# One raw up strip instead of two in every second feed-forward group

## The chip, the cores and the metric

The kernel runs on 8 cores of one Trainium2 chip, the same program on each. A time is the device time in microseconds (us) of the slowest core, the median of some runs. Every core computes 64 of the 512 tokens, and loads all weights for itself.

The engines of a core are named as the profile names them: PE multiplies matrices (PEld is its loading of the stationary operand), ACT, DVE and POOL work on whole tiles, SP issues most of the DMAs. Each takes its instructions in the written order and waits on semaphores.

## The reference

One decoder layer: a mixture of three attentions, a cross-attention into 256 memory tokens, and a gated feed-forward part, each followed by a layer norm. Only the last part matters here:

```python
def conv_glu_ffn(x, w_up, conv_w, conv_b, w_down):
    u = x @ w_up                                  # (512, 1024) @ (1024, 5632)
    u = lax.conv_general_dilated(u, conv_w, ...) + conv_b     # causal, depthwise, width 3
    g, val = jnp.split(u, 2, axis=-1)
    return (jax.nn.gelu(g) * val) @ w_down        # (512, 2816) @ (2816, 1024)
...
x = layer_norm(ALPHA * x + conv_glu_ffn(x, w_up[l], conv_w[l], conv_b[l], w_down[l]), ln3_g[l], ln3_b[l])
```

Everything is float32.

## The kernel before

The weights come as 130 *strips* of 128 x 1024 floats (512 KB), in one fixed order, through a ring of 21 slots that SP fills: a load waits until the strip that held its slot before is done with. The feed-forward part has 11 *groups*. Group i multiplies four up strips, `up(i, 0)` to `up(i, 3)`, into 512 columns (256 of the gate, 256 of the value) for the core's 66 rows (64 tokens and 2 before them). From group 3 on it also multiplies two down strips, of the group three before it (`DOWN_LAG`).

A float32 product is made in one of two ways.

- *Split*: ACT rounds the strip to the short type fp32r (`round_strip`, L1099, the high part `w_hi`), DVE subtracts that from the strip (`split_low`, L1424, the low part `w_lo`), and PE adds three products: high by high, high by low, low by high (L1022, six matmuls a strip). Tiles `w_hi`, `w_hi_more` and `w_hi_last` together hold eight such parts, so a strip is rounded once the split strip eight places before it has been multiplied (`LATE_PARTS`, `round_ahead`, `split_ahead`). Its ring slot is free when its low part is made.
- *Raw* (native): PE multiplies the strip as it lies in the ring by the unrounded activations (`up_native`, L1006, two matmuls a strip, which the trace shows as four). ACT and DVE do nothing for it. Its slot is free when PE is done.

`NATIVE_QUARTERS` says which strips of a group are raw: `up(i, 0)` and `up(i, 2)` in every group.

After the four strips of group i, ACT copies the result out (`keep_up`, L1335). PE turns it, in the next group after that group's second strip (`turn_up(i)`, L1033). ACT makes the first tap of the convolution (L1344), DVE the other two (`gates` and `values`, both through L1742 and L1746), ACT the gelu (L1353), DVE the product (`gate`, L1754), ACT its high part (`gate_high`, L1357) and DVE its low part (`gate_low`, L1759). Then the down strips can use it (L1048, L1052 and L1054).

The order is written out by hand, one loop over the groups for each engine. In group i ACT does: `gate_high(i-2)`, first taps of the gate half of group i-1, the rounding behind `up(i, 1)`, first taps of the value half, the rounding behind `up(i, 2)` (none where it is raw), `keep_up(i)`, the rounding behind `up(i, 3)`, the gelu of i-1, and the roundings behind the two down strips. DVE does: `gate_low(i-2)`, the low part behind `up(i, 1)`, `gates(i-1)`, the low part behind `up(i, 2)`, `values(i-1)`, the low part behind `up(i, 3)`, `gate(i-1)`, the low parts behind the down strips.

The start and the end differ. ACT rounds eight strips ahead of group 0, loads another function table (L1325), and enters its loop. In group 0 it also copies the residual out of two banks of PSUM that PE has turned there (L1385, after the rounding behind `up(0, 3)`). `turn_up(0)` writes into these banks, so PE waits for that copy. In group 10 PE has the down strips of groups 7 to 10 left: `down(18)` and `down(19)` need `gate_low(9)`, `down(20)` and `down(21)` need `gate_low(10)`, and the last layer norm follows on DVE.

Of the kernel before, what the change touches and what calls it, by code (L numbers as in the profile page):

```python
# [91 lines left out]
UNIT_AT = {unit: u for u, unit in enumerate(UNITS)}  # L92


NATIVE_QUARTERS = (0, 2)


def is_native(kind, n):

    return kind == "up" and n % 4 in NATIVE_QUARTERS  # L100


SPLIT_UNITS = [u for u, (kind, n) in enumerate(UNITS) if kind != "mk" and not is_native(kind, n)]
N_SPLIT = len(SPLIT_UNITS)
SPLIT_OF = {u: n for n, u in enumerate(SPLIT_UNITS)}
# [172 lines left out]
def build_layer(nc, stream, x_window, x_query, mem_rows, mem_cols, params, tables, last_norm, gate_sums, out):  # L278
# [8 lines left out]
    with ctx:  # L287
# [225 lines left out]
        def part(hi, n):  # L513

            p = PART_AT[n]
            for first, high, low in [(SCORED_PARTS, w_hi_last, w_lo_last), (PARTS, w_hi_more, w_lo_more),
                                     (0, w_hi, w_lo)]:
                if p >= first:
                    return (high if hi else low)[:, p - first, :]
# [5 lines left out]
        def parts_wait(engine, n):  # L525

            by_vector = low_by_vector(n)
            count = sum(1 for m in range(n + 1) if low_by_vector(m) == by_vector)
            engine.wait_ge(part_lo_vec if by_vector else part_lo_pool, count)
# [101 lines left out]
        def _(pe):  # L631
# [368 lines left out]
            def up_native(i, q):  # L1000

                u = UNIT_AT["up", 4 * i + q]
                pe.wait_ge(slot_loaded[SLOT[u]], 16 * LOADS[u])
                for k in (2 * q, 2 * q + 1):
                    cs = slice((k % 2) * 512, (k % 2 + 1) * 512)
                    mm = pe.matmul(ps[0:NQ, UP_BANKS[i % 2], :], x1[:, k, :], slot(u)[:, cs], start=(k == 0),  # L1006
                                   stop=(k == KT - 1))
                mm.then_inc(direct_used, 1)

            def up(i, q):  # L1010
                if is_native("up", q):
                    up_native(i, q)
                    return
                n = SPLIT_OF[UNIT_AT["up", 4 * i + q]]
                hi, lo = part(True, n), part(False, n)
                parts_wait(pe, n)
                for k in (2 * q, 2 * q + 1):
                    cs = slice((k % 2) * 512, (k % 2 + 1) * 512)
                    for t, (x, w) in enumerate([(in_hi, hi), (in_hi, lo), (in_lo, hi)]):
                        if i == 0 and k == 2 * q and t == 2:  # L1020
                            pe.wait_ge(in_lo_done[1], q + 1)
                        mm = pe.matmul(ps[0:NQ, UP_BANKS[i % 2], :], x[:, k, :], w[:, cs],  # L1022
                                       start=(k == 0 and t == 0), stop=(k == KT - 1 and t == 2))
                mm.then_inc(split_used, 1)
# [33 lines left out]
            for i in range(GROUPS):  # L1058
                for q in range(4):
                    if q == 0 and i >= 2:  # L1060
                        pe.wait_ge(up_evac, i - 1)
                    if i == 0:
                        pe.wait_ge(in_hi_done[1], q + 1)
                    up(i, q)
                    if q == 1 and i >= 1:
                        turn_up(i - 1)
                if i == 0:

                    for k in range(KT):
                        mm = pe.transpose(ps[0:OWN, RES_BANKS[k // 4], (k % 4) * P:(k % 4 + 1) * P],  # L1070
                                          x1[:, k, HALO:NQ], ident[:, :])
                    mm.then_inc(res_turned, 1)
                if i >= DOWN_LAG:
                    for j in range(2):
                        down(2 * (i - DOWN_LAG) + j).then_inc(split_used, 1)
# [9 lines left out]
        def _(act):  # L1085
# [274 lines left out]
            def round_ahead(kind, j):  # L1360

                if is_native(kind, j):
                    return
                n = SPLIT_OF[UNIT_AT[kind, j]] + LATE_PARTS
                if n < N_SPLIT:
                    round_strip(n)
# [576 lines left out]
```

## Time and profile before

| | before |
|---|---|
| time, median of 3 runs | 355.29 us (355.07 to 355.43) |
| the profiled execution's own time | 354.62 us |
| its span on the slowest core (core 3) | 352.7 us |
| spans of the eight cores | 350.8 to 352.7 us |
| PE busy | 331.5 us (94%) |
| DVE busy | 218.2 us (62%) |
| ACT busy | 186.2 us (53%) |

The span runs from the first to the last instruction; about 1.9 us of the profiled execution lie around it. The feed-forward part begins at 248.6 us and its last matmul ends at 345.5 us. All times in rows are microseconds from the start of the span on the core named, core 3 where none is.

### The profile page before, as it was taken

The numbers are of one execution on the slowest core, as the hardware profiler recorded it, in microseconds if no ns is written. First come the engines' busy times: TensorE is split into PE (matmuls) and PEld (weight loads), VectorE is DVE, ScalarE is ACT, GpSimd is POOL, SyncE is SP. The second block draws the span as 40 slices with busy tenths as digits, with TensorE's granted clock in tenths as the row PEclk, the third lists the DMA queues.
The fourth block names the chain that finished last, engine by engine and source line by source line (L and its number), as shares of the span: only waits on it lengthen the run. The fifth ranks groups of instructions, "written<-read, shape, count | busy, mean of one in ns | idle before, by whom it ended". The sixth has DMA issues, their size and how long they took to land.

```text
span 352.7 us, 4845 instructions; the slowest of 8 cores (350.8 to 352.7 us)
## 1 busy us (share of the span) xinstructions
PE 331.5 (94%) x1725; PEld 229.8 (65%) x1725; DVE 218.2 (62%) x426; ACT 186.2 (53%) x339; POOL 75.8 (21%) x39
## 2 busy tenths in 40 slices
PE   5999999999999999979699999799989999999991
PEld 4777877666677677547459999777534555555550
DVE  3741433667585475796702247674987787778876
ACT  4633413854444353737115558451886777777770
POOL 0049605340000000387501325190000000000000
PEclk9699999999999999998899999899999999999998
DMA  7999954692000313579984691999699999998001
GB/s 200 308 291 345 328 185 174 207 288 104 0 0 2 119 61 119 165 228 302 326 293 139 222 322 45 333 249 315 194 324 313 333 342 341 308 323 311 3 0 30
DMA packets 21094, 74.87 MB, mean 212 GB/s; under 512 B 2373, under 2 KB 2501, under 8 KB 20685
## 3 DMA queue, kind: packets, MB, share of 16 engines
q1 hardware_dynamic: 20618, 71.40, 62.9%
q10 hardware_dynamic: 453, 3.17, 2.9%
q8 instruction: 13, 0.21, 0.2%
q14 instruction: 10, 0.08, 0.1%
HBM read 74.29 MB, written 0.27 MB: 211 GB/s over the span
## 4 chain that ended last, share of the span: by engine, by line
PE 80%; DVE 10%; ACT 4%; issue 3%; DMA 2%; SPq 0%; DVEq 0%; ACTq 0%
PE ps L662 13%; PE ps L723 12%; PE ps L680 12%; PE ps L1006 9%; PE ps L1022 8%; PE ps L890 4%; PE ps L755 4%; PE ps L789 3%; PE ps L950 2%; DVE w_lo L1424 2%; PE ps L934 2%; PE ps L901 2%; PE ps L1054 2%; PE ps L1048 2%; PE ps L770 2%
## 5 line engine op out<-in xcount | busy, mean ns | idle before, releaser
L1099 ACT ACTIVATE w_hi<-ring 128x1024 fp32r<-128x1024 f32 x49 | 50.9, 1054 | 34.6 <-PE ps L662 13.3
L1424 DVE TENSOR_TENSOR w_lo<-ring,w_hi 128x1024 fp32r<-128x1024 f32 x33 | 48.1, 1475 | 8.6 <-ACT w_hi L1099 8.6
L598 POOL TENSOR_TENSOR w_lo<-ring,w_hi 128x1024 fp32r<-128x1024 f32 x16 | 43.0, 2704 | 32.9 <-ACT w_hi L1099 32.9
L662 PE MATMUL ps<-x_hi,w_hi 128*128 128x512 f32 x64 | 27.3, 426 | 2.9 <-DVE x_lo L1442 2.9
L598 POOL TENSOR_TENSOR w_lo_more<-ring,w_hi_more 128x1024 fp32r<-128x1024 f32 x4 | 10.1, 2517 | 85.2 <-ACT w_hi_more L1099 85.2
L1176 ACT ACTIVATE prob_rows<-prob_rows,neg_max 66x512 f32<-66x512 f32 x20 | 14.4, 722 | 23.2 <-DVE neg_max L1546 23.2
L1006 PE MATMUL ps<-ring,tab_rows 128*66 128x512 f32 x56 | 26.4, 593 | 0.0
L662 PE MATMUL ps<-x_lo,w_hi 128*128 128x512 f32 x64 | 26.2, 409 | 0.0
L662 PE MATMUL ps<-x_hi,w_lo 128*128 128x512 f32 x64 | 25.9, 405 | 0.0
L680 PE MATMUL ps<-w_hi,x_hi 128*128 128x512 f32 x64 | 25.9, 405 | 0.0
L680 PE MATMUL ps<-w_hi,x_lo 128*128 128x512 f32 x64 | 24.9, 390 | 0.0
L680 PE MATMUL ps<-w_lo,x_hi 128*128 128x512 f32 x64 | 24.9, 390 | 0.0
L1424 DVE TENSOR_TENSOR w_lo_more<-ring,w_hi_more 128x1024 fp32r<-128x1024 f32 x12 | 15.7, 1316 | 10.8 <-ACT w_hi_more L1099 10.8
L1475 DVE TENSOR_TENSOR k_lo<-ps,k_hi 128x512 fp32r<-128x512 f32 x8 | 5.5, 692 | 26.9 <-ACT k_hi L1105 26.9
L1546 DVE CUSTOM_DVE_ANT_0 prob_rows<-ps,bias_rows 66x512 f32<-66x512 f32 x20 | 13.4, 683 | 11.7 <-issue 10.4
L1344 ACT ACTIVATE bias_rows<-ps,cols 128x64 f32<-128x64 f32 x44 | 15.3, 402 | 9.6 <-PE ps L1033 9.5
L662 PEld LDWEIGHTS ps<-x_hi,w_hi 128*128 128x128 f32 x64 | 12.7, 198 | 9.6 <-issue 3.1
L1099 ACT ACTIVATE w_hi_more<-ring 128x1024 fp32r<-128x1024 f32 x16 | 16.5, 1048 | 0.0
L680 PEld LDWEIGHTS ps<-w_hi,x_hi 128*128 128x128 f32 x64 | 12.0, 188 | 5.3 <-issue 2.9
L662 PEld LDWEIGHTS ps<-x_hi,w_lo 128*128 128x128 f32 x64 | 12.7, 199 | 2.9
L662 PEld LDWEIGHTS ps<-x_lo,w_hi 128*128 128x128 f32 x64 | 12.7, 199 | 2.5
L680 PEld LDWEIGHTS ps<-w_hi,x_lo 128*128 128x128 f32 x64 | 12.0, 188 | 2.6
(249 smaller groups left out, 774.4 us busy)
## 6 DMA issues: line engine op xcount, KB each, us to landing
ring<-stream SPq DMA_DIRECT2D x97, 512.0 KB, 10.3
extra<-stream SPq DMA_DIRECT2D x18, 512.0 KB, 10.6
forget_rows<-stream SPq DMA_DIRECT2D x7, 512.0 KB, 11.5
prob_rows<-stream SPq DMA_DIRECT2D x6, 512.0 KB, 10.8
x_raw<-x_window SPq DMA_DIRECT2D x8, 256.0 KB, 6.7
ring<-stream SPq DMA_DIRECT2D x4, 256.0 KB, 7.0
mem_t<-mem_cols ACTq DMA_DIRECT2D x1, 1024.0 KB, 10.7
mem_tok<-mem_rows ACTq DMA_DIRECT2D x1, 1024.0 KB, 14.9
```

What stands on the lines that cost most here:

```text
L598: pool.tensor_tensor(part(False, n), slot(u), part(True, n).bitcast(F32), ALU.subtract).then_inc(part_lo_pool, 1)
L662: mm = pe.matmul(ps[:, bank, :], w[:, rows], x[:, k, :], start=(k == 0 and t == 0), stop=(k == KT - 1 and t == 2))
L680: mm = pe.matmul(ps[:, tok, :], x[:, 2 * q + k, ts], w[:, cs], start=(q == 0 and k == 0 and t == 0), stop=(q == 3 and k == 1 and t == 2))
L723: mm = pe.matmul(ps[0:NQ, banks[h], :], x[:, n, :], w[:, cs], start=(n == 0 and t == 0), stop=(n == KT - 1 and t == 2))
L755: mm = pe.matmul(ps[0:NQ, S_BANK[m], :], q[rows, kt, :], k[rows, kt, :], start=(t == 0), stop=(t == 2))
L890: mm = pe.matmul(ps[:, MEMQ_BANKS[j % 2], h * NQ:h * NQ + WIDE], slot(u)[:, c:c + P], act_flat[:, f * NQ:f * NQ + WIDE], start=(k == 0), s ...
L1006: mm = pe.matmul(ps[0:NQ, UP_BANKS[i % 2], :], x1[:, k, :], slot(u)[:, cs], start=(k == 0), stop=(k == KT - 1))
L1022: mm = pe.matmul(ps[0:NQ, UP_BANKS[i % 2], :], x[:, k, :], w[:, cs], start=(k == 0 and t == 0), stop=(k == KT - 1 and t == 2))
L1099: act.activation(part(True, n), slot(u), ACT.Copy).then_inc(part_hi, 1)
L1176: act.activation(row, row, ACT.Exp, bias=neg_max[:, m:m + 1], scale=-1.0, accum_out=den[:, m:m + 1]).then_inc(exp_done, 1)
L1344: ins = act.activation(conv[:, i % 2, j, :], ps[:, UP_T_BANKS[g][i % 2], j % 2 * NQ + HALO:(j % 2 + 1) * NQ], ACT.Identity, bias=col(COL_C ...
L1424: vec.tensor_tensor(part(False, n), slot(u), part(True, n).bitcast(F32), ALU.subtract)\
```

## The change

The raw strips become a table of two entries, taken by turns: even groups (0, 2, 4, 6, 8, 10) multiply only `up(i, 0)` raw, odd groups still `up(i, 0)` and `up(i, 2)`. So in six groups `up(i, 2)` is split.

```diff
-NATIVE_QUARTERS = (0, 2)
+NATIVE_QUARTERS = [(0,), (0, 2)]
 
 
 def is_native(kind, n):
 
-    return kind == "up" and n % 4 in NATIVE_QUARTERS
+    return kind == "up" and n % 4 in NATIVE_QUARTERS[n // 4 % 2]
...
             def up(i, q):
-                if is_native("up", q):
+                if is_native("up", 4 * i + q):
```

Each of the six strips gets a rounding on ACT, a low part on DVE and six matmuls of L1022 on PE in place of two of L1006. Because the roundings go eight split strips ahead, what each of them handles moves too: the eight that lie ahead of group 0 reach to group 2 now, and to group 3 before. The order of the loads does not change; the slots that they go into do.

On ACT, from the table load on, into group 0 (L1335 is `keep_up(0)`, L1385 the residual's copies), before:

```order
L1325 ACT_TABLE_LOAD
L1328 DMA mem_tok<-last_norm 64x2048
L1099 ACTIVATE w_hi<-forget_rows 128x1024
L1335 ACTIVATE tab_rows<-ps,cols 66x512
L1099 ACTIVATE w_hi<-extra 128x1024
L1385 ACTIVATE mem_t<-ps 64x512 x2
```

and now:

```order
L1325 ACT_TABLE_LOAD
L1328 DMA mem_tok<-last_norm 64x2048
L1099 ACTIVATE w_hi<-prob_rows 128x1024
L1099 ACTIVATE w_hi<-forget_rows 128x1024
L1335 ACTIVATE tab_rows<-ps,cols 66x512
L1099 ACTIVATE w_hi_more<-forget_rows 128x1024
L1385 ACTIVATE mem_t<-ps 64x512 x2
```

A third rounding stands between the table load and the residual's copies.

On DVE in group 10 (L1742 and L1746 are `gates(9)` and then `values(9)`, L1754 is `gate(9)`, the last L1759 `gate_low(9)`), before:

```order
L1759 TENSOR_TENSOR gated<-bias_rows,gated 128x2x64
L1424 TENSOR_TENSOR w_lo_more<-ring,w_hi_more 128x1024
L1742 SCALAR_TENSOR_TENSOR bias_rows<-ps,cols,bias_rows 128x64 x2
L1746 SCALAR_TENSOR_TENSOR bias_rows<-ps,cols,bias_rows 128x64 x2
L1742 SCALAR_TENSOR_TENSOR bias_rows<-ps,cols,bias_rows 128x64 x2
L1746 SCALAR_TENSOR_TENSOR bias_rows<-ps,cols,bias_rows 128x64 x2
L1424 TENSOR_TENSOR w_lo_more<-ring,w_hi_more 128x1024
L1754 TENSOR_TENSOR bias_rows<-bias_rows 128x128
L1759 TENSOR_TENSOR gated<-bias_rows,gated 128x2x64
```

and now:

```order
L1759 TENSOR_TENSOR gated<-bias_rows,gated 128x2x64
L1424 TENSOR_TENSOR w_lo<-ring,w_hi 128x1024
L1742 SCALAR_TENSOR_TENSOR bias_rows<-ps,cols,bias_rows 128x64 x2
L1746 SCALAR_TENSOR_TENSOR bias_rows<-ps,cols,bias_rows 128x64 x2
L1424 TENSOR_TENSOR w_lo<-extra,w_hi 128x1024
L1742 SCALAR_TENSOR_TENSOR bias_rows<-ps,cols,bias_rows 128x64 x2
L1746 SCALAR_TENSOR_TENSOR bias_rows<-ps,cols,bias_rows 128x64 x2
L1424 TENSOR_TENSOR w_lo<-ring,w_hi 128x1024
L1754 TENSOR_TENSOR bias_rows<-bias_rows 128x128
L1759 TENSOR_TENSOR gated<-bias_rows,gated 128x2x64
```

A low part stands between the two halves of the convolution, as in every even group.

## Rows read from the trace of the kernel before

**Rows 1.** The chain that ended last, shares of the span by engine.

```profile
PE 80%; DVE 10%; ACT 4%; issue 3%; DMA 2%; SPq 0%; DVEq 0%; ACTq 0%
```

**Rows 2.** The same chain, group 4: start, us, engine, tile, line, count.

```profile
279.02 1.72 PE ps L1006 x4
280.74 1.40 PE ps L1022 x6
```

**Rows 3.** Busy us in stretches, groups 4 and 10: columns in the first line.

```profile
core 3: us, PE busy (x) PEld busy (x) DVE busy (x) ACT busy (x) POOL busy (x), PEclk, DMA share, GB/s
278.90:287.20 8.30, 8.30 (x34) 4.25 (x33) 6.63 (x15) 6.13 (x12) 0.00 (x0) 1.00 0.98 335
328.80:337.00 8.20, 8.20 (x33) 4.23 (x32) 6.67 (x14) 6.03 (x11) 0.00 (x0) 1.00 0.00 0
```

**Rows 4.** Timeline of ACT, group 0: start, us, instruction [idle before <-releaser].

```profile
257.48 1.06 ACT L1099 ACTIVATE w_hi<-forget_rows 128x1024 fp32r<-128x1024 f32 x1
258.45 0.67 ACT L1335 ACTIVATE tab_rows<-ps,cols 66x512 f32<-66x512 f32 x1
259.02 1.04 ACT L1099 ACTIVATE w_hi<-extra 128x1024 fp32r<-128x1024 f32 x1
259.96 1.06 ACT L1385 ACTIVATE mem_t<-ps 64x512 f32<-64x512 f32 x2
```

**Rows 5.** Timeline of PE, groups 0 and 1.

```profile
251.73 1.88 PE L1006 MATMUL ps<-ring,tab_rows 128*66 128x512 f32 x4
...
258.58 0.39 PE L1022 MATMUL ps<-w_hi_more,in_lo 128*66 128x512 f32 x1
260.69 0.44 PE L1033 MATMUL ps<-ident,tab_rows 66*128 66x66 f32 x4 [1.72 <-ACT mem_t L1385]
```

**Rows 6.** Timeline of DVE, low parts of the second to fourth split strip.

```profile
250.73 1.22 DVE L1424 TENSOR_TENSOR w_lo<-ring,w_hi 128x1024 fp32r<-128x1024 f32 x1
251.86 2.35 DVE L1424 TENSOR_TENSOR w_lo_more<-ring,w_hi_more 128x1024 fp32r<-128x1024 f32 x2
```

**Rows 7.** Timeline of DVE, group 10.

```profile
334.12 1.23 DVE L1424 TENSOR_TENSOR w_lo_more<-ring,w_hi_more 128x1024 fp32r<-128x1024 f32 x1 [1.39 <-ACT w_hi_more L1099]
...
337.16 1.23 DVE L1424 TENSOR_TENSOR w_lo_more<-ring,w_hi_more 128x1024 fp32r<-128x1024 f32 x1 [0.28 <-ACT w_hi_more L1099]
338.30 0.28 DVE L1754 TENSOR_TENSOR bias_rows<-bias_rows 128x128 f32<-128x128 f32 x1
338.96 0.29 DVE L1759 TENSOR_TENSOR gated<-bias_rows,gated 128x128 fp32r<-128x128 f32 x1 [0.38 <-ACT gated L1357]
```

**Rows 8.** Timeline of PE around `down(18)`.

```profile
339.08 0.40 PE L1054 MATMUL ps<-w_lo,gated 128*64 128x512 f32 x1
339.40 0.65 PE L1052 MATMUL ps<-w_hi,gated 128*64 128x512 f32 x2
```

**Rows 9.** Timeline of PE, an earlier wait, core 3.

```profile
222.46 0.72 PE L934 MATMUL ps<-forget_rows,mem_tok 128*128 128x132 f32 x4 [2.13 <-DVE gated L1692]
```

**Rows 10.** Stretches behind that wait, core 0, then core 3; the last behind rows 5's.

```profile
core 0: us, PE busy (x) PEld busy (x) DVE busy (x) ACT busy (x) POOL busy (x), PEclk, DMA share, GB/s
222.20:224.00 1.80, 1.80 (x17) 1.80 (x18) 0.63 (x4) 0.56 (x2) 0.00 (x0) 1.00 1.14 330
224.00:228.00 4.00, 4.00 (x36) 4.00 (x36) 3.06 (x7) 3.12 (x7) 1.31 (x1) 1.00 0.90 253
...
222.20:224.00 1.80, 1.54 (x14) 1.55 (x14) 0.90 (x4) 0.28 (x1) 0.00 (x0) 0.92 1.03 405
224.00:228.00 4.00, 4.00 (x23) 4.00 (x23) 1.91 (x6) 2.18 (x6) 0.00 (x0) 0.61 1.01 311
...
261.30:264.70 3.40, 3.40 (x12) 1.51 (x11) 1.88 (x6) 2.54 (x6) 0.00 (x0) 1.00 1.04 296
```

**Rows 11.** Spans of the slowest two cores, and their clocks.

```profile
core 3: 352.7 us, clock 0.972
core 4: 352.2 us, clock 0.972
```

**Rows 12.** Timeline of SP: the last loads of strips.

```profile
306.43 3.54 SPq L549 DMA_DIRECT2D ring<-stream  x3
```

**Rows 13.** DMA issues of the page: count, size, median us to landing.

```profile
ring<-stream SPq DMA_DIRECT2D x97, 512.0 KB, 10.3
```

## The prediction

> **What bounds the kernel now.** I read the chain of waits first: 80% of it is PE [rows 1], so what PE does not have to do is worth time wherever PE is not held up by another engine. Then the stretches of the feed-forward part: from group 4 on PE is busy for the whole of a group, 8.30 of 8.30 us, while DVE has 6.63 and ACT 6.13 [rows 3]. In these groups PE alone sets the pace. Last the timelines where the engines meet, at the start and at the end of the part, because there PE does wait: 1.72 us in group 1 for ACT's copy of the residual [rows 5], and in group 10 for DVE's low part of the gate, whose end at 339.25 us lets `down(18)` start at 339.40, some 0.1 us later than PE alone would have (one matmul began at 339.08, and they follow each other every 0.23 us) [rows 7, 8]. So a gain on PE counts between these two places and not ahead of the first, and more work for ACT or DVE counts at the two places and not between.
>
> **PE.** A raw strip takes 1.72 us on the chain and a split one 1.40 [rows 2]: 0.32 us saved for each of six, 1.92 in all. The one in group 0 lies ahead of the first wait, so it brings nothing but a longer wait. Five are left, in groups 2, 4, 6, 8 and 10: -1.60 us.
>
> The rows can be set beside a rule. The Trainium skill (FP8 and Floating Point Precision, TensorE Precision Notes) counts four passes for a true float32 product. By passes alone, four against the three products of a split strip, a quarter of 1.72 us would go, 0.43 a strip and 2.15 for five, and the time below would come out 0.55 us lower. The rows show 0.32, since the six matmuls take more than passes alone, and I go by them.
>
> **The start.** ACT runs without a pause through the rounding, `keep_up(0)`, the next rounding and the copies of the residual [rows 4], and PE begins its turn 0.73 us after the first copy starts (259.96 to 260.69) [rows 4, 5]. The change puts one more rounding ahead of the copies. From the start of a rounding to the start of what follows it is 0.94 us (259.02 to 259.96), so PE is let go at 261.63: +0.94 us. Nothing hides it, since ACT has no idle time there; the upper bound is a rounding's full 1.06 [rows 4], and there is no lower one below 0.94 for the same reason.
>
> PE comes to that wait hardly earlier. Its strip `up(0, 2)` is now split and needs the second low part, which DVE ends at 251.95 (250.73 + 1.22) [rows 6], while PE would start it at 251.73 [rows 5]: 0.22 of the 0.32 us are lost, and PE arrives at about 258.87 in place of 258.97 (258.58 + 0.39). The third low part ends at 253.08 (251.86 + 1.22), before PE needs it. So the wait grows from 1.72 to some 2.8 us.
>
> **The clock behind that wait.** What such a wait does to PE's clock is the dearest term, and the trace shows it only for other lengths. On core 3 a wait of 2.13 us [rows 9] was followed by a granted clock of 0.92 over 1.8 us and 0.61 over 4 us, that is a stretch at the lower of the two levels (1.2 instead of 2.4 GHz); it cost 0.08 x 1.8 + 0.39 x 4 = 1.70 us of full clock [rows 10]. Five of the eight cores show such a fall there (1, 3, 4, 5, 6), and three the same wait and a clock of 1.00, as core 0 [rows 10]. The wait of 1.72 us in group 1 was followed by 1.00 on all eight, as on core 3 [rows 10]. So 1.7 us are too short, 2.1 us are enough on five cores of eight, and 2.8 us should be enough on most: I take three in four for a single core, and nearly certainly some of those with the longest spans. The price lies between 0 (no fall) and 1.70 us. PE is full behind the wait, so a fall there costs close to all of it; I take 1.5, since a little of the low stretch can fall into the wait itself.
>
> The Trainium skill (TensorE: Matmul & The Clock Gate, What's actually happening) says that the monitor which sets the clock runs free of the program, so that the same work finds it at different points; five cores of eight with one and the same wait agree with that. Another section of that page (HAM oscillation) gives a rule of thumb on idle gaps by which a gap of this size would do no harm; that is the first rival below, and the five cores speak against the rule.
>
> The time is the slowest core's. Core 3 is 0.5 us ahead of the next [rows 11]. If it keeps its clock (one in four) and core 4 or another loses it, the total is some 0.5 us less; with a few cores close together I take off 0.2 us.
>
> **Between the two places.** In an even group DVE gets one low part more: 1.13 us from start to start (250.73 to 251.86) [rows 6], 6.63 + 1.13 = 7.76 of the 7.98 us that the group then takes (8.30 - 0.32). ACT gets 0.94: 7.07 of 7.98. Both stay below PE. DVE's extra work stands ahead of `values` and delays `gate` by about a microsecond, but the down strips of a group come three groups later, so nobody waits. Parts are rounded eight split strips ahead, which is 1.8 groups now and was 2. I cost this at nothing; if that cover were gone it is the third rival. The loads are the same bytes in the same order, the last three are issued by 310 us [rows 12] and land some 10.3 us after issue [rows 13], well ahead of group 10; a converted strip frees its slot earlier than a raw one. Nothing.
>
> **The end.** Up to group 10 PE is ahead by 0.94 - 4 x 0.32 = -0.34 us (the fifth strip comes later in that group), and DVE with it. Then DVE's way to `gate_low(9)` has one low part more, +1.13. In its place goes DVE's pause of 0.28 us before the low part at 337.16 [rows 7], because ACT has rounded that strip by then. So `gate_low(9)` and `down(18)` come at -0.34 + 1.13 - 0.28 = +0.5 us against before, where PE would have been at 0.94 - 1.60 = -0.66. This costs 1.16 us; PE then waits 1.3 us before `down(18)`, and all that follows, the last gate and the layer norm, follows `gate_low(9)`. The lower bound is 0 (the chain hides its extra low part), the upper 1.44 (the pause does not go).
>
> **Sum**, against the profiled execution's 354.62 us: +0.94 (start) - 1.60 (five strips) + 1.16 (end) + 1.5 (clock) - 0.2 (not always the slowest core) = +1.8, 356.4 us. The median of the runs is 0.67 us above the profiled execution, so I forecast 357.1 us, with a range of its own of 356.5 to 357.6.
>
> **Rivals.**
> - *The clock stays up.* All else as above: +0.94 - 1.60 + 1.16 = +0.5, 355.8 us. For it: the 1.72 us wait and three cores of eight at 2.13. Against it: eight cores would have to keep it, or at least all those with the longest spans, with a wait half as long again.
> - *Only PE counts.* The wait at the start is filled otherwise and the end hides its low part: 6 x -0.32 = -1.92, 353.4 us, faster; it decides if ACT's copy is not what PE waits for, or if DVE gains what it lacks in group 10. For it: PE is 80% of the chain. Against: rows 4 and 5 name the copy, and 0.1 us of slack at `down(18)` is none.
> - *DVE becomes the bound of the even groups.* If its pause of 1.39 us for ACT's rounding at the head of a group [rows 7] stays, an even group takes 6.63 + 1.13 + 1.39 = 9.15 us in place of 7.98, +1.2 in groups 4, 6 and 8, +3.5 on the forecast: 360.6 us. It decides only once DVE's lag eats the lead of eight strips, 1.8 groups of 8 us. The pause is a wait for PE's turn and shrinks as DVE gets later, which speaks against it.
>
> **How the numbers follow.** Forecast 0.70, first rival 0.19, second (with halves of it, such as no cost at the end) 0.07, third 0.04. A measurement of this kernel can tell about 0.2%, 0.7 us, from no change: up to 356.0 is the same. The first rival is the same, the second faster, the forecast and the third slower: slower 0.74, same 0.19, faster 0.07. The range leaves out the second and third rivals and the lower edge of the first: 355.4 (0.4 below the first rival) to 357.8 (the forecast with a clock price of 1.70, the upper bound of the end and no 0.2 taken off would be 357.8).
>
> **What would show it.** On the timeline of PE, the wait before L1033 in group 1 near 2.8 us, named for ACT's residual copy; a granted clock below 1.00 in the 3 to 4 us behind it on most cores; groups 4 and 6 about 8.0 us long with PE full; a wait of about 1.3 us before `down(18)`, for DVE. The forecast is wrong if the clock behind the first wait is 1.00 on the cores with the longest spans, if that wait has not grown, or if PE waits for parts within groups 2 to 9.

## The result, and the profile after

The changed kernel takes 357.70 us (median of 4 runs, 357.00 to 358.08), the kernel before 355.36 us in the same comparison. The ratio is 1.0064, with a 95% interval of 1.0047 to 1.0082: it is slower by 2.3 us. The profiled execution took 357.0 us, and its slowest core is core 5. Some executions of any of these kernels take 3% longer or more, with a lower clock on some of the cores; all medians, ratios and spans below leave them out, as well as two cores of the one trace that shows it.

The chain that ended last, by engine (shares of the span), answers to [rows 1]: PE has gone from 80 to 78% and DVE from 10 to 12.

```profile
PE 78%; DVE 12%; ACT 4%; issue 3%; DMA 2%; SPq 0%; DVEq 0%; ACTq 0%
```

The spans of the cores lay between 350.8 and 352.7 us before; three of the eight now:

```profile
core 0: 354.9 us, clock 0.972
...
core 2: 351.7 us, clock 0.975
...
core 5: 355.2 us, clock 0.965
```

The part that the change touches begins 247 to 249 us into a span, and what lies ahead of it differs between cores. So I read the part alone: on the timeline of PE, from the start of its first up matmul to the end of its last down matmul. These rows are of the slowest core, core 5: start, us, instruction, and in brackets the idle time ahead of it and what ended that.

```profile
249.37 1.93 PE L1006 MATMUL ps<-ring,tab_rows 128*66 128x512 f32 x4
...
252.87 0.41 PE L1022 MATMUL ps<-w_hi,in_hi 128*66 128x512 f32 x1 [0.19 <-DVE w_lo L1424]
...
259.41 0.39 PE L1022 MATMUL ps<-w_hi_more,in_lo 128*66 128x512 f32 x1
262.41 0.67 PE L1033 MATMUL ps<-ident,tab_rows 66*128 66x66 f32 x4 [2.62 <-ACT mem_t L1385]
...
341.91 0.64 PE L1052 MATMUL ps<-w_hi,gated 128*64 128x512 f32 x2 [1.06 <-DVE gated L1759]
...
347.61 0.39 PE L1054 MATMUL ps<-w_lo,gated 128*64 128x512 f32 x1
```

The part takes 348.00 - 249.37 = 98.6 us; it took 96.9 on every core before. The wait in group 1 is 2.62 us, where [rows 5] has 1.72, and a wait of 1.06 us stands before `down(18)`, where [rows 8] has none to speak of. Between these two places no wait is left. The wait of 0.2 us before `down(20)`, for the last `gate_low`, was there before; core 3 of the kernel before:

```profile
342.53 0.65 PE L1052 MATMUL ps<-w_hi_more,gated 128*64 128x512 f32 x2 [0.17 <-DVE gated L1759]
```

Read on all eight cores, the part of the changed kernel falls into three kinds:

| cores | the part, us | PE's clock behind the wait in group 1 |
|---|---|---|
| all eight, before | 96.8 to 96.9 | 1.00 |
| 2, 6 | 97.15 | 1.00 |
| 1, 3, 4, 5, 7 | 98.6 to 98.8 | one low stretch |
| 0 | 100.1 | two low stretches, one right behind the other |

The busy time of each engine in stretches shows the clock (columns: us, PE, PEld, DVE, ACT and POOL busy with counts, granted clock, share of DMA, GB/s); core 2, then core 5, then core 0:

```profile
260.40:264.00 3.60, 3.59 (x15) 1.80 (x16) 2.08 (x4) 2.59 (x7) 0.00 (x0) 1.00 1.01 305
...
262.00:265.40 3.40, 2.99 (x7) 1.20 (x8) 1.64 (x2) 2.98 (x7) 0.00 (x0) 0.50 0.93 265
280.00:288.00 8.00, 8.00 (x35) 4.55 (x34) 7.22 (x15) 6.77 (x13) 0.00 (x0) 1.00 1.03 358
...
260.00:263.40 3.40, 2.77 (x7) 1.20 (x8) 1.64 (x3) 3.02 (x8) 0.00 (x0) 0.51 0.98 271
263.40:266.80 3.40, 3.40 (x8) 1.52 (x7) 2.38 (x9) 0.17 (x1) 0.00 (x0) 0.50 0.97 312
266.80:270.00 3.20, 3.20 (x12) 1.44 (x11) 1.16 (x2) 1.83 (x3) 0.00 (x0) 0.99 1.03 333
```

A granted clock of 0.50 is the lower level, 1.2 GHz. On core 5 it cost 98.6 - 97.15 = 1.45 us, on core 0 100.1 - 97.15 = 2.95 us. The same matmul shows both levels on core 0's timeline: in the low stretch one begins 0.43 us after the other, behind it 0.24.

```profile
264.94 0.63 PE L1022 MATMUL ps<-w_lo_last,in_hi 128*66 128x512 f32 x1
265.37 0.63 PE L1022 MATMUL ps<-w_hi_last,in_lo 128*66 128x512 f32 x1
...
268.93 0.40 PE L1022 MATMUL ps<-w_lo_last,in_hi 128*66 128x512 f32 x1
269.17 0.39 PE L1022 MATMUL ps<-w_hi_last,in_lo 128*66 128x512 f32 x1
```

The row of group 4 (280.00:288.00) answers to [rows 3]: PE is still busy for all of it, DVE and ACT have come nearer, 7.22 and 6.77 of 8.00 us. So the trace already has the four terms of the prediction in it: a longer wait at the start, shorter groups, a new wait at the end, and the clock. The experiments take them apart.

### The profile page after: what moved, and what is told of

Read it like the earlier page. It is cut to its first block, busy times and chain, and to the rows that moved or that the text cites. A ratio compares the mean times of both kernels' runs of the same rounds, so it can differ in the third digit from the quotient of the medians.

```text
span 355.2 us, 4893 instructions; the slowest of 8 cores (351.7 to 355.2 us)
## 1 busy us (share of the span) xinstructions
PE 331.4 (93%) x1737; PEld 231.9 (65%) x1737; DVE 224.4 (63%) x432; ACT 191.6 (54%) x345; POOL 75.7 (21%) x39
## 4 chain that ended last, share of the span: by engine, by line
PE 78%; DVE 12%; ACT 4%; issue 3%; DMA 2%; SPq 0%; DVEq 0%; ACTq 0%
PE ps L662 13%; PE ps L723 12%; PE ps L680 12%; PE ps L1022 9%; PE ps L1006 7%; PE ps L890 4%; PE ps L755 4%; DVE w_lo L1424 3%; PE ps L789 3%; PE ps L950 2%; PE ps L934 2%; PE ps L901 2%; PE ps L1054 2%; DMA x_raw<-x_window 2%; PE ps L1048 2%
## 5 line engine op out<-in xcount | busy, mean ns | idle before, releaser
L1099 ACT ACTIVATE w_hi<-ring 128x1024 fp32r<-128x1024 f32 x54 | 56.4, 1056 | 34.8 <-PE ps L662 14.8
L1424 DVE TENSOR_TENSOR w_lo<-ring,w_hi 128x1024 fp32r<-128x1024 f32 x38 | 54.2, 1437 | 9.2 <-ACT w_hi L1099 9.1
L1006 PE MATMUL ps<-ring,tab_rows 128*66 128x512 f32 x40 | 18.9, 594 | 0.0
L1424 DVE TENSOR_TENSOR w_lo_more<-ring,w_hi_more 128x1024 fp32r<-128x1024 f32 x9 | 12.0, 1339 | 5.6 <-ACT w_hi_more L1099 5.6
L1424 DVE TENSOR_TENSOR w_lo_last<-ring,w_hi_last 128x1024 fp32r<-128x1024 f32 x10 | 12.1, 1222 | 5.3 <-ACT w_hi_last L1099 5.3
L1022 PE MATMUL ps<-w_hi,in_hi 128*66 128x512 f32 x32 | 15.1, 473 | 0.2 <-DVE w_lo L1424 0.2
L1099 ACT ACTIVATE w_hi_last<-ring 128x1024 fp32r<-128x1024 f32 x14 | 14.5, 1049 | 0.4 <-PE ps L950 0.4
```

What stands on the lines that cost most here:

```text
L1099: act.activation(part(True, n), slot(u), ACT.Copy).then_inc(part_hi, 1)
L1424: vec.tensor_tensor(part(False, n), slot(u), part(True, n).bitcast(F32), ALU.subtract)\
```

## The experiments

Against the prediction's own theory (the two ends cost nearly what the strips bring, and the clock makes the kernel slower) stand two others: the loss is in the length of the longer waits, whatever the clock does, or it lies within the groups, as DVE becomes their bound. "The part" is always the stretch read above.

### One end of the change at a time

Three kernels change the list of the groups with one raw strip: without group 0, without group 10, and without both. The first reads as follows; the other two differ in the tuple, `(0, 2, 4, 6, 8)` and `(2, 4, 6, 8)`.

```diff
-NATIVE_QUARTERS = [(0,), (0, 2)]
+SPLIT_MORE = (2, 4, 6, 8, 10,)
+NATIVE_QUARTERS = [(0,) if i in SPLIT_MORE else (0, 2) for i in range(GROUPS)]
...
-    return kind == "up" and n % 4 in NATIVE_QUARTERS[n // 4 % 2]
+    return kind == "up" and n % 4 in NATIVE_QUARTERS[n // 4]
```

> Group 0 keeps its two raw strips; groups 2, 4, 6, 8 and 10 have one. Theory 1 (the loss stands at the start, where a third rounding delays ACT's residual copies and the longer wait lowers the clock, and at the end, where DVE has one low part more ahead of the last gates): the start is as in the kernel before, the wait in group 1 is 1.7 us again and the clock behind it 1.00 on every core; five strips give 5 x 0.32 = 1.6 us, the end takes some 1.0 back: 354.8 us, 0.6 below the kernel before. Theory 2 (the loss is spread over the even groups, whose extra rounding and low part hold PE up): one strip of six less, so most of the loss stays: 357.3 us. Theory 3 (a split strip is not cheaper on PE): above 355.4 us.

> Group 10 keeps its two raw strips; groups 0, 2, 4, 6 and 8 have one. Theory 1: the start is as in the changed kernel (a wait of 2.6 us, a lowered clock behind it on most cores), the wait before down(18) falls from 1.06 us to below 0.2; one strip's gain goes (0.32) and the end's delay too (1.0): 0.7 below the changed kernel, 357.0 us. Theory 2: 0.3 to 0.4 below the changed kernel, one sixth of the loss, with the wait before down(18) unchanged.

> Only groups 2, 4, 6 and 8 have one raw strip; groups 0 and 10 are as in the kernel before. Theory 1: both losses go, four strips give 4 x 0.32 = 1.3 us: 354.0 us, and the stretch from the first up matmul to the last matmul, 96.9 us before, is 95.6 on every core. Theory 2: four of six even groups still pay, so slower than the kernel before, 356.9 us. Theory 3: 355.4 or above.

| one raw strip in groups | median us | ratio, 95% interval | wait in group 1 | wait before `down(18)` | the part |
|---|---|---|---|---|---|
| 0, 2, 4, 6, 8, 10 (the change) | 357.70 | 1.0064, 1.0047 to 1.0082 | 2.6 | 1.06 | 97.15, or 98.6 to 100.1 |
| 2, 4, 6, 8, 10 | 354.46 | 0.9969, 0.9945 to 0.9994 | 1.7 | 1.06 | 96.2 |
| 0, 2, 4, 6, 8 | 356.75 | 1.0041, 1.0009 to 1.0072 | 2.6 | none | 96.4, or 99.3 to 99.4 |
| 2, 4, 6, 8 | 353.84 | 0.9956, 0.9931 to 0.9982 | 1.7 | none | 95.45 |

PE's waits in the part, without group 0, on core 3 (what is waited for: us in total, times, the longest; of the two for `gated`, the 1.1 stands before `down(18)` and the other before `down(20)`):

```profile
PE ps L1034 <- ACT mem_t L1386: 1.7, 1, 1.7
PE ps L1053 <- DVE gated L1760: 1.2, 2, 1.1
```

The same without group 10, on core 1; the 0.2 us left for `gated` stand before `down(20)`:

```profile
PE ps L1034 <- ACT mem_t L1386: 2.6, 1, 2.6
...
PE ps L1053 <- DVE gated L1760: 0.2, 1, 0.2
```

And the stretches behind that wait of 2.6 us, the same kernel and core:

```profile
260.70:264.10 3.40, 2.78 (x7) 1.20 (x8) 1.62 (x3) 3.03 (x7) 0.00 (x0) 0.50 0.93 295
264.10:267.50 3.40, 3.40 (x8) 1.53 (x7) 2.37 (x9) 0.16 (x1) 0.00 (x0) 0.50 1.00 298
267.50:271.00 3.50, 3.50 (x17) 1.67 (x15) 1.43 (x2) 1.84 (x4) 0.00 (x0) 1.00 1.00 363
```

Each end works by itself. Group 0's strip makes the wait in group 1 and with it the falls of the clock: without it the clock is 1.00 on all eight cores in both kernels. Group 10's makes the wait before `down(18)`. The four strips between, alone, shorten the part on all cores by 96.9 - 95.45 = 1.45 us, 0.36 a strip. With group 0 left out the change makes the kernel faster; so the loss is not in the groups. In the kernel without group 10 two cores of eight lost their clock, and both for two low stretches.

One kernel does only what the others leave out: group 0 alone has one raw strip (the tuple is `(0,)`).

> Only group 0 has one raw strip; groups 1 to 10 have two, as in the kernel before. Theory 1: the start's loss alone: +0.94 us on every core, and a lowered clock behind the wait of 2.6 us that costs 1.45 us on cores with one low stretch and 2.95 on those with two in a row: 97.8 us from the first up matmul to the last where the clock stays, 99.2 and 100.7 where it falls, and 357.5 us in all. Theory 2: 355.5 us.

Measured: 358.2 us, ratio 1.0076, interval 1.0048 to 1.0104. The part is 97.83 us on six cores, 0.94 more than before, and 99.4 and 99.2 on cores 4 and 7. The wait in group 1 is 2.6 us again, and none stands before `down(18)`. The stretch behind the first, core 4:

```profile
260.80:264.20 3.40, 3.29 (x9) 1.43 (x9) 1.64 (x2) 2.68 (x6) 0.00 (x0) 0.51 1.03 312
```

The strip of group 0 alone thus costs about as much as the whole change: 0.94 us on each core, and the clock on a few. All the others together bring something.

### The same wait with PE at work in it

To part the wait's own length from the clock, PE gets matmuls to do while it waits. They write into a bank of PSUM that nobody reads; the layer's own computation stays whole.

```diff
                     up(i, q)
+                    if q == 1 and i == 1:
+                        for _ in range(20):
+                            pe.matmul(ps[:, 4, 0:P], ident[:, :], ident[:, :], start=True, stop=True)
                     if q == 1 and i >= 1:
                         turn_up(i - 1)
```

> The changed kernel with 20 matmuls more of 128 columns, on the identity, into a bank of PSUM that nobody reads, put in PE's queue just ahead of the turn in group 1, so that PE is busy through most of the wait of 2.6 us; all else is as it was. Theory 1, with the clock as the dearest part: the granted clock behind the wait is 1.00 on every core, the stretch from the first up matmul to the last is 97.1 us on every core as on the two cores that kept their clock, and the time is 1.5 to 2.2 us below the changed kernel, 355.5 to 356.2 us. Rival (the fall comes from the other engines' load there, or costs nothing): the clock falls all the same, 357.7 us, or a little above.

This missed: 356.8 us, ratio 1.0039 (1.0011 to 1.0067), and the part took 98.85 us on all cores. I had counted 20 matmuls; the timeline of core 6 shows 40, which take 4.63 us and run past the end of the wait.

```profile
259.22 4.63 PE L1067 MATMUL ps<-ident 128*128 128x128 f32 x40
263.69 0.41 PE L1033 MATMUL ps<-ident,tab_rows 66*128 66x66 f32 x4
```

The clock was 1.00 behind it on all cores, but the length of the wait was not what it should have been. The same again with `range(10)`:

> The changed kernel with 10 matmuls of 128 columns on the identity, read by nobody, put into the wait of group 1; in the run before 20 of them took 4.63 us and overran the wait by some 1.8 us, so these should take 2.3 of its 2.6. Theory 1 (the long wait itself lowers the clock): clock 1.00 on every core there, 97.1 us from the first up matmul to the last on each, the time 1.8 to 2.4 us below the changed kernel: 355.5 us. Rival (the wait of 2.6 us costs by its length alone, not by the clock): no change against the changed kernel, 357.5 us.

Measured: 355.08 us, ratio 1.0002, interval 0.9977 to 1.0027. The part takes 97.15 to 97.20 us on all eight cores, just what the change's cores 2 and 6 take, and the turn begins at the same distance from the first matmul. Two stretches of core 0, the fill and the end of the wait in the first:

```profile
260.00:264.00 4.00, 3.62 (x22) 2.23 (x22) 2.47 (x4) 3.87 (x8) 0.00 (x0) 1.00 0.97 301
264.00:268.00 4.00, 4.00 (x15) 1.92 (x14) 3.68 (x10) 2.35 (x5) 0.00 (x0) 1.00 1.03 310
```

PE's waits in the part, the same core:

```profile
PE ps L1052 <- DVE gated L1762: 1.2, 2, 1.1
PE ps L1033 <- ACT mem_t L1388: 0.4, 1, 0.4
```

Everything of the change is still there, the turn released by ACT as late as before the fill; only PE's idle time went from 2.6 to 0.4 us, and with it the falls of the clock (none on the 16 cores of the two filled kernels), and the loss, as near as 0.25% can tell. This is the run that decides: with the clock kept, no change in time can be told.

How a fall on some cores gets into the time of the slowest can be read from the spans that every run lists:

| | mean over cores and runs | slowest core, mean over runs |
|---|---|---|
| the change (4 runs) | 353.23 | 355.82 |
| the change, wait filled (9 runs) | 352.22 | 353.62 |
| difference | 1.0 | 2.2 |

A mean core loses 1.0 us, the slowest 2.2. These are four runs against nine, of separate comparisons, so that the 2.2 is good to about 1 us either way. The falls come on one core or another, and in each of the three traced kernels with the wait of 2.6 us the slowest core is one that had them.

### The wait taken away

ACT's copies of the residual move ahead of the second and third rounding in group 0.

```diff
-                round_ahead("up", 4 * i + 2)
+                if i > 0:
+                    round_ahead("up", 4 * i + 2)
                 keep_up(i)
-                round_ahead("up", 4 * i + 3)
-                if i >= 1:
-                    gelus(i - 1)
                 if i == 0:
                     act.wait_ge(res_turned, 1)
...
+                    round_ahead("up", 4 * i + 2)
+                round_ahead("up", 4 * i + 3)
+                if i >= 1:
+                    gelus(i - 1)
```

> The changed kernel with its three raw strips in eight, but in group 0 ACT makes keep_up and the residual's copies ahead of the second and the third rounding behind the table load, not behind them. Theory 1: PE is let go about 1.9 us earlier than in the changed kernel, the wait in group 1 falls from 2.6 to 0.8 us, the clock behind it stays at 1.00; the end still pays 1.06 us before down(18): 0.94 + 0.96 us off the start and the fall gone, 353.7 us (95.3 us from the first up matmul to the last). Rival (the two delayed roundings make PE wait for parts in group 3): the same wait appears later, 355.3 us or above.

Measured: 353.2 us, ratio 0.9942, interval 0.9923 to 0.9962. The timeline of ACT in group 0, core 5, against [rows 4]:

```profile
257.85 1.07 ACT L1099 ACTIVATE w_hi<-prob_rows 128x1024 fp32r<-128x1024 f32 x1
258.82 0.67 ACT L1335 ACTIVATE tab_rows<-ps,cols 66x512 f32<-66x512 f32 x1
259.39 1.06 ACT L1383 ACTIVATE mem_t<-ps 64x512 f32<-64x512 f32 x2
260.34 1.05 ACT L1099 ACTIVATE w_hi<-forget_rows 128x1024 fp32r<-128x1024 f32 x1
```

PE's wait in group 1, the same core:

```profile
PE ps L1033 <- ACT mem_t L1383: 0.7, 1, 0.7
```

The copies start two roundings earlier, the wait is 0.7 us, no clock falls, and the part takes 95.3 us on all cores: 97.17 - 95.29 = 1.88, about twice the 0.94 of a rounding. The same six strips now make the kernel faster by 0.6%, though the new wait before `down(18)` is still there, 1.06 us.

### How far the trade goes

With the copies first, groups 1 to 9 get one raw strip each, and groups 0 and 10, where it costs, keep two. It tests whether DVE becomes the bound where every group has the extra low part.

```diff
+SPLIT_MORE = (1, 2, 3, 4, 5, 6, 7, 8, 9,)
+NATIVE_QUARTERS = [(0,) if i in SPLIT_MORE else (0, 2) for i in range(GROUPS)]
```

> As the run with the copies first, but groups 1 to 9 have one raw strip each, groups 0 and 10 two. Theory 1: nine strips give 9 x 0.32 = 2.9 us, the start 0.96, the end costs nothing: 93.1 us from the first up matmul to the last, 351.5 us. Theory 2 (DVE becomes the bound when every group has the extra low part, 7.76 of 7.98 us): PE waits for parts or for the convolution in groups 4 to 9, up to 1.2 us a group: 355 us or above.

Measured: 350.8 us, ratio 0.9872, interval 0.9832 to 0.9912, the best of all. The part takes 92.7 us on cores 0 to 5: nine strips of 0.36 and 0.95 of the wait are 4.2 off 96.9. Two groups, core 4:

```profile
280.00:288.00 8.00, 8.00 (x36) 4.59 (x35) 8.00 (x17) 7.85 (x15) 0.00 (x0) 1.00 1.00 362
288.00:296.00 8.00, 8.00 (x36) 4.59 (x35) 8.00 (x19) 7.38 (x13) 0.00 (x0) 1.00 1.01 333
```

All of PE's waits in the part, the same core:

```profile
PE ps L1034 <- ACT mem_t L1384: 0.8, 1, 0.8
PE ps L1053 <- DVE gated L1762: 0.2, 1, 0.2
```

DVE is busy for the whole of a group, as PE is, and yet PE waits for no part. Its pauses are gone, but what it makes is still in time. One step further, groups 1 to 9 without any raw strip:

```diff
+NATIVE_QUARTERS = [() if i in SPLIT_MORE else (0, 2) for i in range(GROUPS)]
```

> As the run with groups 1 to 9, but these nine groups have no raw strip at all: two roundings and two low parts a group more than the kernel before. Where theory 2's bound lies: DVE then has 6.63 + 2 x 1.13 = 8.89 us of work in a group for which PE would need 8.30 - 2 x 0.32 = 7.66, so DVE should set the pace, PE waits for low parts within the groups from 4 on, and a group takes 8.8 to 8.9 us, 0.8 to 0.9 longer than with one raw strip: some 5 to 8 us above that run, 356 to 359 us. If PE alone counted, 2.9 us below it: 347.9 us.

Measured: 357.98 and 359.21 us in two runs, beside 354.94 to 357.11 of the kernel before; too few for a ratio. The part tells more: 100.4 us on all cores. Two groups of core 3:

```profile
297.60:306.40 8.80, 8.18 (x38) 4.63 (x37) 8.80 (x17) 8.12 (x15) 0.00 (x0) 1.00 1.00 323
306.40:315.20 8.80, 8.17 (x38) 4.64 (x37) 8.80 (x17) 8.11 (x15) 0.00 (x0) 1.00 1.00 311
```

A wait in the second of them, on the timeline of PE:

```profile
309.18 0.50 PE L1049 MATMUL ps<-w_hi,gated 128*128 128x512 f32 x1 [0.39 <-DVE w_lo L1427]
```

Here DVE is full and PE is not, 8.18 of 8.80 us, and it waits for low parts: the bound has gone over. With one raw strip a group the two are level. The low parts are not all of it: of the waits that the view lists for the part on this core, 7.4 us together, the largest item is ACT's copy of a group's result, ahead of two of PE's turns (1.1 us in an early group, 2.4 in group 10):

```profile
PE ps L1034 <- ACT tab_rows L1336: 3.5, 2, 2.4
```

## Why the prediction came out as it did

The time, 357.70 us, lies in the range of 355.4 to 357.8, and the direction is the one forecast. It is 0.6 us over the forecast, and 0.1 over the narrower range that the forecast had for itself. The clock's term was too small, and the other terms together a little too large, so that two errors in part made up for each other; and the chance of a fall on a single core was reasoned wrongly.

- **The start**, +0.94 us: held. The turn begins 13.04 us after the first up matmul (262.41 - 249.37) and 12.10 before (260.69 [rows 5], less the 248.59 at which core 3 began): +0.94. PE's wait there is 2.62 us and not 2.8, since its way to it got no shorter by the tenth that I gave it. The wait of 0.19 us before `up(0, 2)` is there, where I had 0.22.
- **The strips**, 0.32 us each: a little too small. The kernel with only the four strips between shows 0.36, so that five bring 1.8 and not 1.60. The rows of the chain still read as in [rows 2], 1.72 for a raw strip and 2.78 for two split ones; the rest of the 0.36 lies outside these rows, and why stays open.

The chain of the changed kernel, core 5: a raw strip in the low stretch, then the raw strip of group 4, the split one behind it, and the two behind the turn, one of them converted.

```profile
263.08 2.95 PE ps L1006 x4
...
281.85 1.72 PE ps L1006 x4
...
285.21 2.78 PE ps L1022 x12
```

Four passes against three products, which I had set beside the rows (the Trainium skill, FP8 and Floating Point Precision, TensorE Precision Notes), would make it 0.43 a strip; the measured 0.36 lies between that and the rows, and decides.

- **The end**, +1.16 us: held within a tenth. DVE's timeline in group 10, core 5, has the converted strip's low part between the two halves of the convolution, and the pause of 0.28 us of [rows 7] before the third low part is gone, as forecast:

```profile
337.78 1.22 DVE L1424 TENSOR_TENSOR w_lo<-extra,w_hi 128x1024 fp32r<-128x1024 f32 x1
...
339.68 1.22 DVE L1424 TENSOR_TENSOR w_lo<-ring,w_hi 128x1024 fp32r<-128x1024 f32 x1
340.81 0.28 DVE L1754 TENSOR_TENSOR bias_rows<-bias_rows 128x128 f32<-128x128 f32 x1
341.47 0.29 DVE L1759 TENSOR_TENSOR gated<-bias_rows,gated 128x128 fp32r<-128x128 f32 x1 [0.38 <-ACT gated L1357]
```

From the turn in group 10 to the last matmul it is 1.08 us more than before on core 2, which kept its clock. PE waits 1.06 us where I had 1.3, but the two are not counted alike. The 1.06 runs from the end that the profile gives to the matmul ahead (340.45 + 0.40), the 1.3 counts 0.23 us from that matmul's start. Counted so, it is 341.91 - 340.45 - 0.23 = 1.23 us, beside the forecast's 0.1 + 1.16 = 1.26, so this held too.

- **These three together** were forecast at +0.5 us. On the cores that kept their clock the part takes 97.15 in place of 96.9 us, +0.25, and the kernel with the filled wait is level with before, 1.0002.
- **The clock**, +1.5 with 0.2 taken off for the slowest core not always falling: this is the term that was mis-sized. One low stretch is what [rows 10] gave: 0.50 over 3.4 us on core 5, 1.70 us of full clock, of which the part grew by 1.45, since the stretch began within the wait. But there can be two in a row, 2.95 us, which the bound of 1.70 left out, since that row showed a single one. The slowest core lost 2.2 us (to about 1 either way), so the term was some 0.9 too little, against 0.25 too much in the other three; that is about the 0.6 by which the forecast was low. Taking off 0.2 was not the fault: if every fall were a single stretch, the slowest core could lose no more than one of them costs. Two in a row on slow cores would explain more than that, but the 2.2 is too rough to show it, and of the four runs only the profiled one shows which cores fell.
- **Three in four** cores to lose their clock: six of eight in the profiled execution, but over the three traced kernels with this wait of 2.6 us it was ten of 24, two of eight in each of the others. So the number for a single core was too high, and the six of eight that agreed with it were luck. What failed is the step from five of eight at 2.1 us to more at 2.8. The wait of [rows 9] stands in every trace of this case, and read there as in [rows 10], in ten kernels, it is followed by a fall on 39 of 80 cores: on none of eight in one execution (groups 1 to 9 without any raw strip), on all eight in another (without group 0). One execution says little about the chance, and the longer wait fell no oftener than the shorter. That the kernel lost by it all the same is again the slowest of eight.
- **Nothing within the groups**: held. No wait stands between the two places on any core, and group 4 takes 8.0 us with PE full.

Of the rivals, *the clock stays up* would have been the result with the wait filled: 355.08 us, where it said 355.8. *Only PE counts* fell with both of its halves: the copy is what PE waits for (moving it made the kernel faster by some 4 us against the change), and the end doesn't hide its low part. *DVE becomes the bound* fell by more than was needed: not even nine groups with the extra low part reach it, only groups without any raw strip do, and its pause of 1.39 us at the head of a group shrank with DVE's load (0.78 us in group 4 of the changed kernel, core 5), which had been the argument against it.

That one and the same wait finds the clock otherwise on different cores is what the Trainium skill's statement of a monitor that runs free of the program (TensorE: Matmul & The Clock Gate, What's actually happening) would make of it; the ten of 24 and the 39 of 80 agree. The rule of thumb on idle gaps (the same page, HAM oscillation), by which a wait of this length does no harm, doesn't hold here: 2.6 us of idle time did harm on ten of 24 cores, and the measurement decides.

## What to carry to other kernels

Price a new wait of the engine that sets the pace twice, once by its length and once by what the engine's clock does behind it; when falls come on some cores only, the slowest core pays more than the mean one. Work that moves from the bound engine to its helpers pays in the steady stretch, and costs at the places where the bound engine already waits for a helper, so make such a change group by group and leave those places out. And look whether the wait is there because of an order: two instructions of ACT moved up by two places turned the same change from a loss of 0.6% into a gain of 0.6%.

## What the runs showed of the hardware that I had not expected

- Behind one and the same wait the low level can last twice as long on one core as on another: of the ten cores that fell, seven paid 1.4 to 1.7 us and three 2.9 to 3.0 (core 0 of the change and two cores of the kernel without group 10). What decides between them no run tested; it stays open.
- A wait of 1.7 us in the same place lowered the clock on none of 24 cores (before, and the two kernels without group 0), 2.6 us on ten of 24, and the earlier wait of 2.1 us on 39 of 80.
- Matmuls of a float32 identity are shown as two for each that is written, and 40 of them took 4.63 us.
